# Own rows of a decoder step on eight cores: from one-hot picks out of a common layout to slices of a layout that ends with the core's own block

## The chip, the cores and the metric

The kernel runs on all eight cores of one Trainium2 chip, one program for all of them with data of its own for each core. The metric is device time in microseconds (us) of the slowest core. Cores 0 to 3 form one die, cores 4 to 7 the other.

## What is computed

One step of a two-layer decoder, for a prompt of 1024 tokens and for 8 samples of 4 tokens. Cut to what matters here:

```python
h  = rms_norm(x, g0);  u, z = split(h @ w_in)             # layer 0: pooling mixer, width 2048
for g, w in enumerate((2, 4, 8, 16)):                     # running means over w tokens, 512 channels each
    pooled[g] = (cs[t] - cs[t - w]) / min(t + 1, w) - u[g]
x += ((concat(pooled[g] @ mix[g]) * scale) * silu(z)) @ w_out
h  = rms_norm(x, g1);  q, k, v, z, f = split(h @ w_in)    # layer 1: forgetting attention, 16 heads of 64
logf = log_sigmoid(f + b);  c = cumsum(logf)
p  = softmax(q.k / 8 + c[t] - c[s]  where s <= t)         # prompt; a sample also reads 4096 cached rows
x += ((p @ v) * silu(z)) @ w_out;  y = rms_norm(x, gf)
```

Outputs are y, the last 15 rows of u, the new k, v and logf.

## The kernel before

Activations lie with channels on the 128 partitions and tokens along the free axis: `x` is 128 x 8 x 1032, 1024 prompt tokens and then the core's 4 sample tokens (and 4 of padding). Every fp32 product is made of three, of a rounded high part and a low part of each operand (`hl` holds both parts of the normed activations, `w_hi` and `w_lo` those of a weight chunk; ScalarE makes the high part, GpSimd or VectorE the low one). SyncE loads the weights in chunks into a ring of slots.

Each core does layer 0, and the keys, values and forget gates of layer 1, for all 1024 prompt tokens. Queries, gate, attention and output projection it does for its own 128 tokens ("own block", `OWN` = 132 columns with its 4 sample tokens) and for one sample, whose 32 pages of cached keys and values it gathers by indirect DMA. The program being the same on all cores, the own block stands at a different place on each, so it is picked by `choose`: eight VectorE instructions that multiply the eight blocks by a one-hot column of the constants and add them up, each waiting for the one before (`link`). Picked in this way are `own_x` (the residual), `r_own` (the norm factors), `cq_own` (the forget sums), and, between the steps of the attention, `k_own` and `v_own`, which are only outputs. A causal mask of 128 x 1024, loaded by each core, is added to the scores of every head by a bf16 product with the identity (`score_sums`).

The order within an engine is the order of the code. The stages, with the names used below:

1. Pool stage, to about 673 us: for each of four groups `u`, `z`, `m`, `o` products (`row_step`); VectorE makes the running means (`pool_tile`), and the first w - 1 tokens get their own divisor in two small instructions (L1182, L1183).
2. First value stage: `value_tile(0, j)`, j = 0 to 2, then 16 `own_tile` products, eight for q and eight for the gate. The tiles use two halves of PSUM in turn, so the third needs what `value_out(0, 0)` frees. The gates' log-sigmoid is done in between (`forget_start`, `forget_ratio`, `forget_rows`).
3. Key stage: value tiles of the other quarters with the scores of the cached keys, in eight units. For a unit, GpSimd gathers rows into `k_raw`, VectorE turns them into `kt` (`key_turn`), TensorE multiplies (`unit_scores`). `forget_sums` and `forget_queries` stand ahead of `key_turn(0)` on VectorE.
4. Keys of the prompt (`k` tiles), then the attention: per pair of heads f scores, maximum, exponential, norm, turn (`prompt_turn`), values (`prompt_values`), and beside them five value pages of the sample.
5. Tail: `out_part` with the output weights, residual, norm, store.

## Time and profile before

| | us |
|---|---|
| median of 3 runs (lowest, highest) | 1098.0 (1097.61, 1102.87) |
| profiled execution, slowest core (5) | span 1099.9 |
| spans of cores 0 to 3 | 1074.7, 1076.9, 1080.8, 1074.3 |
| spans of cores 4 to 7 | 1088.7, 1099.9, 1090.2, 1087.8 |
| TensorE, VectorE, ScalarE, GpSimd busy on core 5 | 1023.4, 608.2, 206.5, 338.8 |

The profile is of one execution, and its rows are of core 5 where no other core is named. The page gives no time of that execution beyond its span, and the span lies inside the spread of the timed runs. "PE" is TensorE, "PEld" its weight loads, "DVE" VectorE, "ACT" ScalarE, "POOL" GpSimd, "SP" SyncE. In square brackets stands how long an engine was idle before an instruction, and what ended that. The row of a stretch gives its bounds and length, the busy time of PE, PEld, DVE, ACT and POOL with the number of instructions, the granted TensorE clock as a share of full speed, the busy share of the DMA engines and the GB/s that they moved.

### The profile page before, as it was taken

What the parts mean: (1) busy time and instruction counts of PE and PEld (TensorE: products, weight loads), DVE (VectorE), ACT (ScalarE), POOL (GpSimd) and SP (SyncE); (2) the same over time, 40 slices, a digit from 0 to 9 for tenths busy, and PEclk for the clock granted to TensorE, in tenths of its full rate; (3) what the DMA queues carried; (4) which work ended last, traced back from release to release, by engine and by line L of the source; (5) the groups of instructions that cost most, each with busy time, mean ns of one, the idle gap of its engine ahead of it and who ended that gap; (6) DMA issues with size and microseconds to landing.
All of it is one profiled execution on the core that took longest, in us unless ns stands there. A gap on an engine that the chain in (4) does not pass through costs nothing.

```text
span 1099.9 us, 16293 instructions; the slowest of 8 cores (1074.3 to 1099.9 us)
## 1 busy us (share of the span) xinstructions
PE 1023.4 (93%) x7274; PEld 969.5 (88%) x7274; DVE 608.2 (55%) x815; ACT 206.5 (19%) x261; POOL 338.8 (31%) x185
## 2 busy tenths in 40 slices
PE   5799999999999999999999997885989999988896
PEld 4799999999999999999999997885989999944455
DVE  5795335582326573437682338868656422156586
ACT  5311101002111001110011125243000001033242
POOL 5521313212212212132121219254444312134343
PEclk9899999999999999999999999889999999989999
DMA  8002111102011011121111112064387511156630
GB/s 250 29 30 54 44 49 58 49 29 67 30 58 58 30 49 49 33 73 39 48 38 41 47 50 68 2 191 151 97 251 222 179 52 46 39 175 230 229 134 39
DMA packets 28253, 93.69 MB, mean 85 GB/s; under 512 B 3412, under 2 KB 4596, under 8 KB 28152
## 3 DMA queue, kind: packets, MB, share of 16 engines
q1 hardware_dynamic: 18424, 58.68, 17.0%
q0 software_dynamic: 9328, 33.84, 9.8%
q8 instruction: 57, 0.93, 0.3%
q10 hardware_dynamic: 432, 0.14, 0.1%
q14 instruction: 12, 0.10, 0.0%
HBM read 90.44 MB, written 2.20 MB: 84 GB/s over the span
## 4 chain that ended last, share of the span: by engine, by line
PE 79%; DVE 12%; issue 1%; DMA 1%; another core or an unknown queue 0%; ACT 0%; POOL 0%; DVEq 0%
PE ps L729 61%; PE ps L758 3%; PE ps L803 2%; PE ps L804 2%; PE ps L805 2%; DVE hl L1110 2%; PE ps L975 2%; PE ps L918 2%; PE ps L961 1%; PE ps L1013 1%; PE ps L839 1%; DMA k_raw<-in_cache_k,k_idx 1%; DVE x L1217 1%; DVE own_x L1289 1%; PE ps L924 1%
## 5 line engine op out<-in xcount | busy, mean ns | idle before, releaser
L512 POOL TENSOR_TENSOR w_lo<-w_raw,w_hi 128x1024 fp32r<-128x1024 f32 (+2 forms) x98 | 228.6, 2341 | 607.3 <-ACT w_hi L587 607.2
L729 PE MATMUL ps<-hl,w_hi 128*128 128x344 f32 (+1 forms) x1920 | 360.0, 323 | 22.2 <-DVE hl L1110 20.0
L729 PEld LDWEIGHTS ps<-hl,w_hi 128*128 128x128 f32 x1920 | 315.8, 191 | 24.5 <-issue 15.7
L729 PE MATMUL ps<-hl,w_lo 128*128 128x344 f32 (+1 forms) x960 | 205.4, 322 | 0.0
L587 ACT CAST w_hi<-w_raw 128x1024 fp32r<-128x1024 f32 (+2 forms) x105 | 101.3, 972 | 470.2 <-DMA w_raw<-in_weights 469.9
L729 PEld LDWEIGHTS ps<-hl,w_lo 128*128 128x128 f32 x960 | 162.5, 190 | 0.0
L1217 DVE TENSOR_TENSOR x<-x,ps 128x1032 f32<-128x1032 f32 x64 | 78.6, 1229 | 70.6 <-PE ps L729 70.2
L803 PE MATMUL ps<-w_hi,hl 128*128 128x256 f32 (+1 forms) x288 | 84.6, 294 | 9.3 <-DVE hl L1110 6.7
L729 PE MATMUL ps<-y_hi,w_hi 128*128 128x344 f32 (+1 forms) x384 | 81.4, 320 | 2.7 <-DVE t L1204 1.6
L804 PE MATMUL ps<-w_lo,hl 128*128 128x256 f32 (+1 forms) x288 | 83.1, 289 | 0.0
L805 PE MATMUL ps<-w_hi,hl 128*128 128x256 f32 (+1 forms) x288 | 83.0, 288 | 0.0
L729 PE MATMUL ps<-y_lo,w_hi 128*128 128x344 f32 (+1 forms) x384 | 81.1, 320 | 0.0
L729 PE MATMUL ps<-y_hi,w_lo 128*128 128x344 f32 (+1 forms) x384 | 81.0, 319 | 0.0
L1198 DVE TENSOR_TENSOR t<-ps,r_bc 128x1032 f32<-128x1032 f32 x16 | 19.7, 1233 | 97.6 <-PE ps L729 97.6
L729 PEld LDWEIGHTS ps<-y_hi,w_hi 128*128 128x128 f32 x384 | 63.6, 188 | 3.7 <-DVE x L1217 1.8
L803 PEld LDWEIGHTS ps<-w_hi,hl 128*128 128x128 f32 x288 | 56.0, 194 | 11.9 <-issue 5.6
L729 PEld LDWEIGHTS ps<-y_hi,w_lo 128*128 128x128 f32 x384 | 64.1, 188 | 0.0
L729 PEld LDWEIGHTS ps<-y_lo,w_hi 128*128 128x128 f32 x384 | 63.9, 188 | 0.0
L628 ACT ACTIVATE t<-t 128x1032 f32<-128x1032 f32 x16 | 17.1, 1068 | 236.8 <-DVE t L1198 236.8
L1204 DVE SCALAR_TENSOR_TENSOR t<-ps,par,t 128x1032 f32<-128x1032 f32 x16 | 20.7, 1292 | 66.3 <-PE ps L729 66.3
L805 PEld LDWEIGHTS ps<-w_hi,hl 128*128 128x128 f32 x288 | 55.9, 194 | 0.0
L804 PEld LDWEIGHTS ps<-w_lo,hl 128*128 128x128 f32 x288 | 55.9, 194 | 0.0
(221 smaller groups left out, 1337.9 us busy)
## 6 DMA issues: line engine op xcount, KB each, us to landing
w_raw<-in_weights SPq DMA_DIRECT2D x86, 512.0 KB, 3.9
x<-in_x_t SPq DMA_DIRECT2D x8, 516.0 KB, 14.1
w_raw<-in_weights SPq DMA_DIRECT2D x16, 256.0 KB, 2.6
d_sb<-decay SPq DMA_DIRECT2D x2, 512.0 KB, 6.7
w_raw<-in_weights SPq DMA_DIRECT2D x2, 408.0 KB, 3.2
out_k<-k_own SPq DMA_DIRECT2D x1, 528.0 KB, 6.5
out_y<-out_g SPq DMA_DIRECT2D x2, 264.0 KB, 2.2
mask_f<-in_mask SPq DMA_DIRECT2D x1, 512.0 KB, 8.1
```

Of the source, the lines that this page charges most:

```text
L512: nc.gpsimd.tensor_tensor(w_lo[s][:, 0:width], w_raw[s][:, 0:width], w_hi[s][:, 0:width].bitcast(F32), ALU.subtract).then_inc(pool_wl, 1)
L587: nc.scalar.copy(w_hi[s][:, 0:width], w_raw[s][:, 0:width]).then_inc(act_wh, 1)
L729: mm = nc.tensor.matmul(out, w, a[b], start=first and i == 0, stop=last and i == 2)
L758: mm = nc.tensor.matmul(ps[:, 3 * half, 0:2 * OWN], w[:, c], both[:, k, :, :].rearrange("p h t -> p (h t)"), start=k == 0 and w is w_hi[s] ...
L803: nc.tensor.matmul(out, high, w_hi[s][:, c], start=k == 0, stop=False)
L804: nc.tensor.matmul(out, high, w_lo[s][:, c], start=False, stop=False)
L805: mm = nc.tensor.matmul(out, low, w_hi[s][:, c], start=False, stop=k == KT - 1)
L918: nc.tensor.matmul(ps[:, score_bank(r) + b, :], q_t[rows, f, 0:P], k_all[rows, f, 512 * b:512 * b + 512], start=True, stop=False, tile_pos ...
L975: mm = nc.tensor.matmul(aux[HD * r:HD * r + HD, 0:P], v_sb[:, i, c:c + HD], p_t[r][:, i, :], start=i == 0, stop=i == TT - 1, tile_position ...
L1110: V.scalar_tensor_tensor(h_lo[:, k, :], x[:, k, :], par[:, W_G + KT * n + k:W_G + KT * n + k + 1], h_hi[:, k, :].bitcast(F32), ALU.mult, A ...
L1204: freed(V.scalar_tensor_tensor(thirds(t1[:, 0:T]), half_ps(TILE[key][0]), par[:, col:col + 1], thirds(t2[:, 0:T]), ALU.mult, ALU.mult), key)
L1217: freed(V.tensor_tensor(row, row, half_ps(TILE[key][0]), ALU.add), key)
```

## The change

The prompt rows of core c are laid out to end with its own block: the first (7 - c) x 128 columns of `x` are zeros, then come the 128 (c + 1) tokens up to and including its own. The own block is columns 896 to 1023 on each core, with the sample's 4 right behind. So `choose` and its uses go: `own_x` is one copy, `r_own` a slice of `r_bc`, the q and gate products read `hl` itself (two stretches of 132 columns, one of the high and one of the low part, where `own_hl` had one of 264), `cq_own` is a slice of `f_sum`, and k and v go out from `k_all` and `v_sb`. The mask is 128 x 128 and is added to the last 128 score columns alone; absent keys get a large number as a seventeenth row of the forget sums, loaded by DMA. The divisor of the first tokens is applied at the start of each of eight blocks, from a table that is neutral but for the block where the prompt starts. The log forget values are multiplied by a keep table. The constants that each core loads at the start have 322 columns instead of 217. Prompt outputs of logf are taken from every core's last block, as the others are.

```diff
-C_ID, C_OH, C_KB, C_ROW, C_HEAD = 0, 128, 136, 140, 141
+C_ID, C_KB, C_ROW, C_HEAD = 0, 128, 132, 133
+C_KEEP, C_LS, C_SEL, C_TM, C_END = 322, 322, 578, 834, 962
+def first_block(core):
+    return TT - 1 - core
-def causal(core):
-    return np.where(np.arange(SEQ)[None] > P * core + np.arange(P)[:, None], NEG, 0.0).astype(np.float32)
+def absent(core):
+    return np.where(np.arange(SEQ)[None] < P * first_block(core), -NEG, 0.0).astype(np.float32)
...
@@ sync_program
                 if CH[n] == ("g", 0, 7):
                     sp.wait_ge(pe_ns, 2)
-                    sp.dma_start(mask_f[:, :], mask).then_inc(ld_mask, 16)
+                    sp.dma_start(mask_f[:, :], consts[:, C_TM:C_END]).then_inc(ld_mask, 16)
+                    sp.dma_start(f_sum[NH:NH + 1, :], pad).then_inc(ld_pad, 16)
...
                 if CH[n] == ("w", 0, 1):
                     sp.dma_start(vs_out, vs_new[0:NQ, :]).then_inc(st_v, 16)
-                    sp.wait_ge(dve_ko, 1)
-                    sp.dma_start(k_out, k_own[:, :, :]).then_inc(st_k, 16)
-            sp.wait_ge(dve_vo, 1)
-            sp.dma_start(v_out, v_own[:, :]).then_inc(st_v, 16)
+                    sp.dma_start(v_out, v_sb[:, TT - 1, :]).then_inc(st_v, 16)
+                    wait_out(sp, ("k", 0, KT - 2))
+                    wait_out(sp, ("k", 0, KT - 1))
+                    sp.dma_start(k_out, k_all[:, :, SEQ - P:SEQ + NQ]).then_inc(st_k, 16)
@@ tensor_program
-                    pe.wait_ge(dve_ol, KT)
-                    own_tile(c, n, own_hl)
+                    own_tile(c, n, lambda k: own_rows[:, :, T * k + SEQ - P:T * k + SEQ + NQ])
...
-                nc.tensor.matmul(out, ident_b[:, :], mask_b[:, c], start=False, stop=False)
+                if b == 1:
+                    nc.tensor.matmul(out[:, 512 - P:512], ident_b[:, :], mask_b[:, :], start=False, stop=False)
@@ pool_tile
-                link(V.tensor_tensor(nxt[:, e], cur[:, e], con[:, C_INV:C_INV + w - 1], ALU.mult))
-                link(V.tensor_tensor(nxt[:, e], nxt[:, e], u_sb[:, e], ALU.subtract))
+                nxt_e, cur_e, u_e = (t[:, PAD:PAD + SEQ].rearrange("p (b t) -> p b t", t=P)[:, :, 0:w - 1] for t in (nxt, cur, u_sb))
+                link(V.scalar_tensor_tensor(nxt_e, inv_e, 1.0 / w, cur_e, ALU.max, ALU.mult))
+                link(V.tensor_tensor(nxt_e, nxt_e, u_e, ALU.subtract))
@@ forget_rows, forget_queries
-                V.scalar_tensor_tensor(A, A, 0.0, B, ALU.min, ALU.subtract).then_inc(dve_lf, 1)
+                link(V.scalar_tensor_tensor(A, A, 0.0, B, ALU.min, ALU.subtract))
+                V.tensor_tensor(lf[0][:, :, :], lf[0][:, :, :], con[:, C_KP:C_KP + NT].unsqueeze(2).to_broadcast([P, NT, NH]),
+                                ALU.mult).then_inc(dve_lf, 1)
-                choose(cq_own[:, :], lambda i: f_sum[:, P * i:P * i + P])
+                cq_own = f_sum[0:NH, SEQ - P:SEQ]
@@ after layer 0
-            for step in range(3):
-                own_columns(step)
+            V.tensor_copy(own_x[:, :, :], x[:, :, SEQ - P:SEQ + NQ]).then_inc(dve_own, 1)
             norm_factor(1)
-            for step in range(3, TT - 1):
-                own_columns(step)
             norm_row(1, ("v", 0, "t", 0))
-            own_columns(TT - 1)
...
-            own_low()
-            choose(r_own[:, 0:P], lambda i: r_bc[:, P * i:P * i + P])
@@ attention loop and its end
-                if 0 < f < KT:
-                    own_rows(2 * f)
...
-                if f == 0:
-                    own_rows(0)
-                if f < KT - 1:
-                    own_rows(2 * f + 1)
...
             gate_low(KT - 1)
-            own_rows(NH - 1)
```

On VectorE, between the end of layer 0 (the low parts `hl`) and the first output of the first value stage (`v_sb`), there stood before:

```order
L1110 SCALAR_TENSOR_TENSOR hl<-x,par,hl 128x1032 x5
L1291 TENSOR_SCALAR own_x<-x,con 128x8x128
L1289 SCALAR_TENSOR_TENSOR own_x<-x,con,own_x 128x8x128 x2
L1116 TENSOR_SCALAR r_col<-ps 128x8
...
L1289 SCALAR_TENSOR_TENSOR own_x<-x,con,own_x 128x8x128 x4
L1125 COPY r_bc<-ps 128x512
L1126 COPY r_bc<-ps 128x8
L1289 SCALAR_TENSOR_TENSOR own_x<-x,con,own_x 128x8x128
L1394 MEMSET lf_163 128x16
L1395 COPY own_x<-x 128x8x4
L1303 TENSOR_SCALAR v_sb<-ps,r_col 128x256
```

and now, in the same place:

```order
L1113 SCALAR_TENSOR_TENSOR hl<-x,par,hl 128x1032 x5
L1372 COPY own_x<-x 128x1056
L1119 TENSOR_SCALAR r_col<-ps 128x8
L1120 TENSOR_SCALAR r_col<-ps 8x1
L1122 RECIPROCAL r_col<-r_col 128x9
L1128 COPY r_bc<-ps 128x512
L1129 COPY r_bc<-ps 128x8
L1376 MEMSET lf_158 128x16
L1298 TENSOR_SCALAR v_sb<-ps,r_col 128x256
```

Nine instructions have become one, and none is left between the norm factors `r_bc` and the values but a memset.

On TensorE, in the scores of a pair of heads in the attention (L918 the products of q and k, L924 the mask, L925 the forget sums), there stood before:

```order
L918 MATMUL ps<-k_all,q_t 128x512 x2
L924 MATMUL ps<-mask_b,ident_b 128x512
L925 MATMUL ps<-ckq,st_all 128x512
L924 MATMUL ps<-mask_b,ident_b 128x512
L925 MATMUL ps<-ckq,st_all 128x512
L918 MATMUL ps<-k_all,q_t 128x512 x2
L924 MATMUL ps<-mask_b,ident_b 128x512
L925 MATMUL ps<-ckq,st_all 128x512
L924 MATMUL ps<-mask_b,ident_b 128x512
L925 MATMUL ps<-ckq,st_all 128x512
```

and now:

```order
L920 MATMUL ps<-k_all,q_t 128x512 x2
L928 MATMUL ps<-ckq,st_all 128x512 x2
L920 MATMUL ps<-k_all,q_t 128x512 x2
L927 MATMUL ps<-mask_b,ident_b 128x128
L928 MATMUL ps<-ckq,st_all 128x512
L927 MATMUL ps<-mask_b,ident_b 128x128
L928 MATMUL ps<-ckq,st_all 128x512
```

Two of the four mask products are gone, and the other two have 128 columns instead of 512.

On SyncE, from the sample's values (`out_vs`) to the last stores, there stood before:

```order
L490 DMA out_vs<-vs_new 4x1024
L492 DMA out_k<-k_own 128x1056
L458 DMA w_raw_92<-in_weights 128x1024
...
L458 DMA w_raw_143<-in_weights 128x1024
L494 DMA out_v<-v_own 128x1024
L497 DMA out_y<-out_g 128x528 x2
```

and now:

```order
L495 DMA out_vs<-vs_new 4x1024
L496 DMA out_v<-v_sb 128x1024
L499 DMA out_k<-k_all 1024x1x132
L462 DMA w_raw_91<-in_weights 128x1024
...
L462 DMA w_raw_139<-in_weights 128x1024
L502 DMA out_y<-out_g 128x528 x2
```

The store of v has moved ahead of the last six weight chunks, and the store of k waits for the last key tile and not for picked rows; it has 1024 rows of 132 numbers instead of 128 rows of 1056.

## Rows read from the trace of the kernel before

**Rows 1.** The page: header, busy time, granted clock in slices, chain by engine

```profile
span 1099.9 us, 16293 instructions; the slowest of 8 cores (1074.3 to 1099.9 us)
...
PE 1023.4 (93%) x7274; PEld 969.5 (88%) x7274; DVE 608.2 (55%) x815; ACT 206.5 (19%) x261; POOL 338.8 (31%) x185
...
PEclk9899999999999999999999999889999999989999
...
PE 79%; DVE 12%; issue 1%; DMA 1%; another core or an unknown queue 0%; ACT 0%; POOL 0%; DVEq 0%
```

**Rows 2.** Score products L918, ns min/median/max, first to last start; core 0, core 5

```profile
L918 PE MATMUL ps<-k_all,q_t x64: 589/641/693, 952.9 to 1030.3; 64*128 64x512 f32 x64
...
L918 PE MATMUL ps<-k_all,q_t x64: 586/693/1220, 961.6 to 1059.7; 64*128 64x512 f32 x64
```

**Rows 3.** Pool stage: timelines (start, us), and a group (busy us, mean ns)

```profile
566.88 0.17 DVE L1182 TENSOR_TENSOR t<-t,con 128x15 f32<-128x15 f32 x1
...
569.51 0.71 PE L729 MATMUL ps<-po_hi,w_hi 128*128 128x344 f32 x3 [0.91 <-issue]
...
L1289 DVE SCALAR_TENSOR_TENSOR r_own<-r_bc,con,r_own 128x128 f32<-128x128 f32 x7 | 2.5, 352 | 0.2
```

**Rows 4.** First value stage: a group, timelines, and one stretch of 5 us

```profile
L1289 DVE SCALAR_TENSOR_TENSOR own_x<-x,con,own_x 128x1024 f32<-128x1024 f32 x7 | 10.4, 1486 | 0.3
...
704.31 2.11 DVE L1395 COPY own_x<-x 128x32 f32<-128x32 f32 x1
...
708.20 0.39 PE L803 MATMUL ps<-w_hi,hl 128*128 128x272 f32 x1 [2.23 <-DVE lf L1307]
...
710.00:715.00 5.00, 5.00 (x31) 5.00 (x31) 4.71 (x17) 0.00 (x0) 0.00 (x0) 0.69 0.03 2
```

**Rows 5.** Key stage: timelines of VectorE and TensorE

```profile
786.56 6.66 DVE L1289 SCALAR_TENSOR_TENSOR cq_own<-f_sum,con,cq_own 16x128 f32<-16x128 f32 x7
...
794.87 4.62 DVE L1451 STREAM_TRANSPOSE kt<-k_raw 128x1024 f32<-128x1024 f32 x4
...
799.55 1.53 PE L839 MATMUL ps<-kt,q_bd 128*32 128x128 f32 x42 [0.54 <-DVE kt L1451]
...
813.27 1.50 PE L839 MATMUL ps<-kt,q_bd 128*32 128x128 f32 x46 [1.50 <-DVE kt L1451]
```

**Rows 6.** Attention, one pair of heads: timelines of TensorE and its weight loads

```profile
1020.49 0.39 PE L924 MATMUL ps<-mask_b,ident_b 128*128 128x512 bf16 x1
...
1020.95 0.39 PE L924 MATMUL ps<-mask_b,ident_b 128*128 128x512 bf16 x1
...
1020.49 0.20 PEld L925 LDWEIGHTS ps<-ckq,st_all 128*128 128x128 f32 x1
```

**Rows 7.** First pairs of heads: timelines of VectorE and TensorE

```profile
976.63 0.75 DVE L1291 TENSOR_SCALAR k_own<-k_all,con 128x1024 f32<-128x1024 f32 x1
...
979.47 1.11 PE L961 MATMUL ps<-con,p_p 128*128 128x128 f32 x4 [2.05 <-DVE p_t L1525]
...
982.52 0.69 PE L998 MATMUL ps<-con,s_sb 128*128 128x128 f32 x2 [1.08 <-DVE p_t L1525]
```

**Rows 8.** Tail: timelines of VectorE and TensorE

```profile
1075.65 3.39 DVE L1289 SCALAR_TENSOR_TENSOR v_own<-v_sb,con,v_own 128x1024 f32<-128x1024 f32 x1
...
1079.95 0.36 PE L758 MATMUL ps<-y_own,w_hi 128*128 128x264 f32 x1 [2.68 <-DVE own_x L1621]
```

**Rows 9.** A DMA issue (KB, us to landing), and two stretches of core 5

```profile
out_k<-k_own SPq DMA_DIRECT2D x1, 528.0 KB, 6.5
...
970.00:980.00 10.00, 6.83 (x27) 3.26 (x28) 5.50 (x14) 4.18 (x8) 1.33 (x2) 0.97 0.86 288
980.00:990.00 10.00, 8.92 (x91) 6.64 (x89) 6.49 (x9) 3.37 (x6) 1.87 (x2) 0.69 0.11 8
```

**Rows 10.** Waits from 961 to 1073 us (total, times, longest)

```profile
PE ps L975 <- issue: 5.8, 12, 1.1
...
DVE s_sb L1499 <- remote: 4.7, 1, 4.7
```

107 lines of the change are left out of this document (38 added, 69 removed).

## The prediction

> **What bounds the kernel now.** I read the page first. TensorE is busy for 1023.4 of 1099.9 us, and the chain that ended last is 79% TensorE and 12% VectorE [rows 1]. So a saving counts where TensorE waits for VectorE, or where TensorE itself does the work that goes. VectorE is busy for 608.2 us, so most of what it is spared is worth nothing by itself. The clock line reads 9 nearly everywhere: full speed with short dips.
>
> Then I read the timelines, stage by stage, for idle time ahead of TensorE's instructions. In the pool stage there is almost none; the one place that this change touches is the first `m` tile of the last group, 0.91 us, where VectorE's last low part had just ended [rows 3]. In the first value stage TensorE waits 2.23 us for the first value output [rows 4]. In the key stage it waits 0.54 and 1.50 us for `kt` [rows 5]. Between the first pairs of heads it waits 2.05 and 1.08 us for a turned half that VectorE copies [rows 7], and in the tail 2.68 us for the residual [rows 8]. In each of these places VectorE was doing picks just before. In the rest of the attention TensorE has no such waits, so there its own mask products are the price.
>
> Last I compared cores. Core 0 has its first and last score products 77 us apart (952.9 to 1030.3), core 5 98 us (961.6 to 1059.7) [rows 2], and on core 5 the sequencers of TensorE and VectorE stand still for 5.8 and 4.7 us with no releaser in the program [rows 10]. That is why core 5 ends last, and nothing in the change aims at it.
>
> **The change part by part.**
>
> *Pool stage: a loss.* L1182 and L1183 worked on 15 columns in the last group at 0.17 us each; now they work on 8 x 15 = 120. The nearest row is the pick of `r_own` with 128 columns, 0.35 us [rows 3]. That is 0.18 us more for each of the two. Three tiles of the group come in one piece on VectorE ahead of the waiting `m` tile, so 3 x 2 x 0.18 = 1.1 us go on the path. The groups with 1, 3 and 7 columns gain at most 8 to 56 columns and TensorE's work covers them. Bounds: 0 (if the length is hidden in the fixed cost) and 2.2 (if three-dimensional operands cost double).
>
> *First value stage: a gain.* The picks of `own_x` are seven at 1.49 us and a first one, then a copy at 2.11 us for the sample's columns [rows 4]. The last pick and that copy, 3.6 us by those rows, stand between the norm factors and the first value output. TensorE waited 2.23 us, less than they take, so the whole wait goes. Behind it the clock is 0.69 between 710 and 715 us [rows 4], a mix of 1.2 and 2.4 GHz: 31% of 5 us, halved work, is 1.6 us lost. The dip follows the idle gap and I take it to go with it. Together 3.8 us; bounds 2.2 (the dip stays) and 3.8. `own_low`, the eight ScalarE copies and `r_own` came while TensorE did the third value tile and were hidden; they are worth nothing. The q and gate products keep 264 columns in two pieces; no row shows a price for the split, and I take 0, with up to 0.01 us for each of 256 products, 2.5 us, as the bad end.
>
> *Gates.* The keep table adds a multiply of 144 columns to `forget_rows`, at 0.35 us by the `r_own` row [rows 3]. TensorE waits for VectorE there, so it counts in full; caught by GpSimd, as the 2.11 us copy was, it could cost 2.1.
>
> *Key stage: a gain.* The picks of `cq_own` took 6.66 us and the first `key_turn` began 1.7 us after them [rows 5]. TensorE's waits there sum to 2.0 us. The turn can't begin before the gathered rows are there, so VectorE will not get all of 6.66, but 2.0 is far less than that: gain 2.0, bounds 0.5 and 2.0.
>
> *First pairs of heads: a gain.* The picks of `k_own` (0.75 us and then 1.3 us each) stand right ahead of the copies for which TensorE waits 2.05 and 1.08 us [rows 7]. Gain 3.1; bounds 1.0 and 3.1, since a core whose sequencers don't stall has smaller waits.
>
> *Masks: a gain on TensorE.* Two mask products follow each other by 0.46 us with a product of `ckq` between them, so each takes 0.23 us of the queue [rows 6]. Two of four go for each of 8 pairs: 8 x 2 x 0.23 = 3.7 us. The other two have 128 columns, but the next weights take 0.20 us to load behind them [rows 6], so I take only 0.03 us each off: 0.5 us. Sum 4.2 us; bounds 3.7 and, if nothing holds up the short ones and they take a quarter of their time, 3.7 + 16 x 0.17 = 6.4. The Trainium skill, "TensorE: Matmul & The Clock Gate", section "Back-to-back issue gap", gives about 81 ns between products of 128 columns. By that page the short masks would save 0.15 us each, 2.4 us in all, and the sum of this part would be 6.1 us. It is given there for streams of equal products, and the load in this trace is twice as long as that, so the row decides.
>
> *Tail: a gain.* The last pick of `v_own` took 3.39 us right ahead of the residual, and TensorE waited 2.68 us for that [rows 8]. Gain 2.7; bounds 2.0 and 2.7.
>
> *Moved stores.* The store of k took 6.5 us to land for 528 KB; that of v is as large. Both now start at about 962 us, with the first eight value pages. At the 288 GB/s of 970 to 980 us, 1.04 MB takes 3.7 us. On core 5 the next stretch moves 8 GB/s [rows 9], so the pages had landed early and the delay is hidden. On a core where the pages are used at once it costs up to 3.7 us, but those end 20 us earlier. I take 0.4 us. The mask's load is 448 KB smaller; nothing waited for it.
>
> Sum: gains 3.8 + 2.0 + 3.1 + 4.2 + 2.7 = 15.8; losses 1.1 + 0.35 + 0.4 = 1.9; net 13.9 us. From the profiled execution's 1099.9 that gives 1086.0. Its span is 1.9 above the median of the runs, 1098.0, so the time to expect is 1098.0 - 13.9 = 1084.
>
> One rule would spoil the first value stage. Suppose GpSimd, which makes low weight parts just then, holds up VectorE's value outputs as it did the copy of 2.11 us [rows 4]. The first output would end some 2 us later, and of the 3.8 us only 1.8 would be left, so the sum would be 1086. The outputs read PSUM and not SBUF, unlike that copy, so I give this a small share of the cases below. The Trainium skill, "SBUF — State Buffer", section "SBUF: two separate sides", calls the port pair of VectorE and GpSimd an exclusive lock that the loser waits out.
>
> **The rivals.** A measurement of this kernel can tell about 0.5%, 5.5 us, from no change.
>
> *A, the sum holds on the slowest core (chance 0.52).* 1079 to 1090, likeliest 1084.
>
> *B, the stalls take back the attention's part (0.2).* If core 5's sequencers are what paces it between the pairs, fewer masks and picks let TensorE run into the same stalls earlier. Then of 3.1 + 4.2 us nothing is left: 1084 + 7.3 = 1091. For it: 5.8 us of such stalls on TensorE [rows 10]. Against it: they are a twelfth of the 98 us.
>
> *C, more than the sum (0.1).* The short masks take a quarter of their time (2.2 us more), and VectorE's shorter program meets its 4.7 us stall at a place that TensorE does not wait for: 1084 - 2.2 - 4.7 = 1077.
>
> *D, the moved stores make it slower (0.07).* They join the value pages on the same DMA engines, and a sequencer that waits for its next instructions behind them stands still longer. The price is a stretch like the 21 us by which core 5's attention is longer than core 0's [rows 2]: 1084 + 21 = 1105. It decides from 19.4 us on, where the time passes 1103.5; one more stall of 4.7 us does not.
>
> *E, no change to be told (0.11).* All low bounds together, 2.2 + 0.5 + 1.0 + 3.7 + 2.0 = 9.4 us, against losses of 2.2 + 2.1 + 2.5 = 6.8 and one page's delay of 0.4: 1096.
>
> **How the numbers follow.** A, B and C lie below 1092.5 and make 0.82, of which I move 0.01 to no change for B's upper side: faster 0.81, same 0.12, slower 0.07. The time is A's, 1084. The range leaves out D and E's upper half: 1076 to 1095.
>
> **What the profile of the changed kernel would show.** The wait of 2.23 us in the first value stage gone and no clock below 1 behind it; first `kt` turn about 3 to 6 us sooner behind the forget sums; the two waits between the first pairs gone; 16 mask products of 128 columns, and a pair of heads about 0.5 us shorter on a core without stalls; `w` products without the wait of 2.7 us; the last group's `m` tile waiting 2.0 instead of 0.9 us. The prediction is wrong if the die with the long attention stalls more or less than before, or if a pair of heads doesn't get shorter.

## The result, and the profile of the changed kernel

The changed kernel takes 1095.2 us (median of 14 executions, lowest 1092.8); the kernel before, executed beside it, 1101.9 us. The ratio is 0.9951, with a 95% interval of 0.9930 to 0.9971: a gain of 5.4 us, surely there, and just at the size that this measurement can tell. I had forecast 13.9 us and a range that ended at 1095.

The page of the profiled execution (1095.7 us; slowest core 1), header, busy time, clock and chain, against [rows 1]:

```profile
span 1093.9 us, 16188 instructions; the slowest of 8 cores (1061.7 to 1093.9 us)
PE 1023.8 (94%) x7258; PEld 973.1 (89%) x7258; DVE 568.3 (52%) x766; ACT 204.0 (19%) x253; POOL 329.9 (30%) x185
PEclk9899999999999999999999999698999999989898
PE 83%; DVE 9%; issue 1%; ACT 1%; another core or an unknown queue 1%; DVEq 0%
```

VectorE lost 40 us of work and 49 instructions; TensorE lost 16 instructions and no busy time. The chain moved from VectorE to TensorE (12 to 9%, 79 to 83%).

The cores by die, in the same execution:

```profile
die 0 (median of its cores): 1086.3 us, clock 0.974
die 1 (median of its cores): 1070.7 us, clock 0.980
```

Now die 0 is the longer one; in the profile of before it was die 1. Which die it is goes with the chip: the experiments ran in four series on four chips, and in every execution behind the ratios below, of whatever kernel, the longer die was die 0 on two of the chips and die 1 on the other two. So from here on I compare the longer die with the longer and the shorter with the shorter. In the timed executions (means over a die's cores) the longer die went from 1092.1 to 1087.9 us, 4.2 us, and the shorter from 1078.2 to 1070.2 us, 8.0 us. The cores of before are those of the next series; three more series have it within 0.5 us of these. The kernel's time is that of the longer die, so almost half of what the shorter die gained is not in it.

Score products of cores 1 and 5 (ns min/median/max, first to last start), against [rows 2]:

```profile
L920 PE MATMUL ps<-k_all,q_t x64: 589/693/1220, 958.7 to 1053.5; 64*128 64x512 f32 x64
```
```profile
L920 PE MATMUL ps<-k_all,q_t x64: 589/641/694, 956.8 to 1031.8; 64*128 64x512 f32 x64
```

Core 5 of the shorter die needs 75 us, core 1 of the longer one 95. The stalls of [rows 10] are still on the longer die; on core 1 in the attention (total, times, longest):

```profile
ACT p_t L667 <- remote: 10.8, 2, 7.6
DVE p_t L1504 <- remote: 9.1, 1, 9.1
PE ps L978 <- issue: 4.6, 7, 1.1
DVE s_sb L1478 <- remote: 4.3, 1, 4.3
PE ps L964 <- issue: 4.3, 8, 0.9
```

("remote" is a wait ended by another core or by a queue that the profile does not tell, "issue" idle time in which the engine waited for nothing that it shows.) No core of the shorter die has a "remote" wait there, nor an "issue" wait of TensorE. On the longer die TensorE's "issue" waits were 2.2 to 6.0 us a core in the kernel before and are 5.3 to 8.8 us now.

Four places of the changed kernel, against [rows 5, 7, 8, 9]: the first key turn (core 5, it began 14.0 us behind the transposed gates, before 15.4); the first turn of the prompt that waits on core 1, for the normed row now and no longer for VectorE's copy; the first product of the third output tile of the tail (core 5), without the wait of 2.68 us; and the store of k, whose landing the profile could not match.

```profile
792.03 4.62 DVE L1430 STREAM_TRANSPOSE kt<-k_raw 128x1024 f32<-128x1024 f32 x4
```
```profile
973.31 1.25 PE L964 MATMUL ps<-con,p_p 128*128 128x128 f32 x8 [1.49 <-DVE p_p L1500]
```
```profile
1051.90 0.34 PE L759 MATMUL ps<-y_own,w_hi 128*128 128x264 f32 x1
```
```profile
out_k<-k_all SPq DMA_DIRECT2D x1, 528.0 KB
```

One thing has to be known for the table below: executions in which some cores ran at a lower granted clock, 13 us longer and more, are left out of ratios and die columns but not of the medians, and of `paired`, whose profiled execution had four cores at 0.81 in the key stage, that were five of seven.

### The profile page after: what moved, and what is told of

It is laid out like the page before. It is cut to its first block, busy times and chain, and to the rows that moved or that the text cites. A ratio compares the mean times of both kernels' runs of the same rounds, so it can differ in the third digit from the quotient of the medians.

```text
span 1093.9 us, 16188 instructions; the slowest of 8 cores (1061.7 to 1093.9 us)
## 1 busy us (share of the span) xinstructions
PE 1023.8 (94%) x7258; PEld 973.1 (89%) x7258; DVE 568.3 (52%) x766; ACT 204.0 (19%) x253; POOL 329.9 (30%) x185
## 4 chain that ended last, share of the span: by engine, by line
PE 83%; DVE 9%; issue 1%; ACT 1%; another core or an unknown queue 1%; DVEq 0%
PE ps L730 62%; PE ps L759 3%; PE ps L806 3%; PE ps L807 3%; PE ps L808 3%; DVE hl L1113 2%; PE ps L920 2%; PE ps L842 1%; PE ps L978 1%; PE ps L1016 1%; PE ps L964 1%; PE ps L928 1%; DVE x L1221 1%; DVE pp_nm L1493 1%
## 5 line engine op out<-in xcount | busy, mean ns | idle before, releaser
L517 POOL TENSOR_TENSOR w_lo<-w_raw,w_hi 128x1024 fp32r<-128x1024 f32 (+2 forms) x98 | 222.3, 2277 | 608.2 <-ACT w_hi L592 608.0
L633 ACT ACTIVATE t<-t 128x1032 f32<-128x1032 f32 x16 | 17.1, 1067 | 229.8 <-DVE t L1202 229.8
```

The costliest lines, as they stand in the source:

```text
L517: nc.gpsimd.tensor_tensor(w_lo[s][:, 0:width], w_raw[s][:, 0:width], w_hi[s][:, 0:width].bitcast(F32), ALU.subtract).then_inc(pool_wl, 1)
```

## Experiments

All are edits of the changed kernel where nothing else is said. Ratios are against the kernel before, executed on the same chip. The die columns are means over cores and executions.

| kernel | median us | ratio (95%) | longer die | shorter die |
|---|---|---|---|---|
| changed | 1095.2 | 0.9951 (0.9930 to 0.9971) | 1087.9 | 1070.2 |
| own_picks | 1095.9 | 0.9967 (0.9939 to 0.9996) | 1088.9 | 1069.8 |
| cq_picks | 1098.4 | 0.9977 (0.9949 to 1.0006) | 1090.1 | 1071.6 |
| kv_picks | 1092.9 | 0.9927 (0.9903 to 0.9951) | 1085.5 | 1071.6 |
| kv_no_tail | 1091.0 | 0.9896 (0.9846 to 0.9945) | 1085.2 | 1069.6 |
| full_masks | 1097.8 | 0.9975 (0.9950 to 1.0000) | 1088.6 | 1072.5 |
| late_stores | 1094.1 | 0.9937 (0.9907 to 0.9968) | 1086.5 | 1068.6 |
| quarter_pages | 1091.7 | 0.9901 (0.9867 to 0.9935) | 1085.3 | 1068.1 |
| quarter_pages_masks | 1095.6 | 0.9955 (0.9922 to 0.9989) | 1088.1 | 1072.6 |
| half_pages | 1078.9 | 0.9799 (0.9764 to 0.9835) | 1072.1 | 1069.4 |
| spread | 1087.9 | 0.9880 (0.9844 to 0.9917) | 1082.3 | 1075.9 |
| spread_masks | 1093.1 | 0.9922 (0.9893 to 0.9951) | 1085.4 | 1080.9 |
| paired | 1102.0 | 0.9869 (0.9818 to 0.9920) | 1079.8 | 1061.8 |
| paired_spread | 1079.8 | 0.9811 (0.9780 to 0.9843) | 1074.6 | 1069.5 |
| before_spread | 1100.1 | 0.9997 (0.9975 to 1.0019) | 1093.7 | 1086.0 |
| before_paired_spread | 1101.6 | 1.0006 (0.9982 to 1.0030) | 1095.1 | 1087.5 |

**The picks of the first value stage, put back.**

```diff
-            V.tensor_copy(own_x[:, :, :], x[:, :, SEQ - P:SEQ + NQ]).then_inc(dve_own, 1)
+            for step in range(3):
+                own_columns(step)
             norm_factor(1)
+            for step in range(3, TT - 1):
+                own_columns(step)
             norm_row(1, ("v", 0, "t", 0))
+            own_columns(TT - 1)
```

> The changed kernel with the eight picks and the sample copy of own_x put back at their old places on VectorE (the picks multiply by 0 and, for the last block, by 1, so the values stay the same). Nothing else of the change is undone. Theory W, as the prediction had it: the first value stage, from the first value product to the first q product, gets 3.8 us longer on every core, and so does the kernel. Theory C: in this stage TensorE is paced by its own slow clock behind the waits for the low parts of hl, and the picks show only where the clock came back early: a core whose clock is at half speed for about 20 us there stays at 45 us from first value to first q product, a core with about 10 us of it goes from 41 to 43 or 44; the mean of the eight cores rises by 0.5 to 2 us, and the kernel by less than 2 us. The first value output comes 2 to 3 us later under both theories.

Measured: 1095.9, within the error of the changed kernel. From first value to first q product the eight cores take 44.3 us on the mean; in eleven profiles without the picks (88 cores) 43.0, in the kernel before 43.9. So the picks cost 1.2 us by these means, with some 0.7 us of error from the spread of eight cores, and not 3.8: theory C. The first value output did come later (on core 1 33.9 us behind the first value product instead of 30.5), and q did not.

Stretches of core 5 of the changed kernel (columns as in [rows 4]) show why:

```profile
680.00:685.00 5.00, 3.25 (x14) 2.68 (x14) 5.00 (x3) 0.29 (x1) 4.86 (x3) 0.53 0.00 0
685.00:690.00 5.00, 3.99 (x17) 3.70 (x17) 4.78 (x3) 0.00 (x0) 1.86 (x1) 0.50 0.01 3
690.00:695.00 5.00, 5.00 (x26) 5.00 (x24) 0.00 (x0) 0.00 (x0) 0.00 (x0) 0.50 0.00 0
695.00:700.00 5.00, 5.00 (x24) 4.96 (x24) 0.43 (x3) 0.21 (x1) 0.00 (x0) 0.50 0.00 0
700.00:705.00 5.00, 5.00 (x38) 4.86 (x38) 2.08 (x8) 2.31 (x3) 0.69 (x1) 0.92 0.00 0
```

Core 1 has the same picture. These are its waits on TensorE just before:

```profile
679.68 0.36 PE L806 MATMUL ps<-w_hi,hl 128*128 128x272 f32 x1 [2.06 <-DVE hl L1113]
681.89 0.60 PE L806 MATMUL ps<-w_hi,hl 128*128 128x272 f32 x1 [0.84 <-DVE hl L1113]
685.22 0.60 PE L806 MATMUL ps<-w_hi,hl 128*128 128x272 f32 x1 [0.92 <-DVE hl L1113]
688.64 0.57 PE L806 MATMUL ps<-w_hi,hl 128*128 128x272 f32 x1 [1.01 <-DVE hl L1113]
```

TensorE waits four times for the low parts of `hl`, falls to half speed (0.50, that is 1.2 of 2.4 GHz) and stays there until 700 us, busy all the while from 690 on. The sum of squares, the spreading and the second value tile run at half speed, so the value outputs are early and nobody needs them yet. In this profile the half speed lasted 20 us on five cores (45 us for the stage) and 10 to 14 us on three (41 to 42 us).

All cores sorted by how long this half speed lasted tell more than the means (length of the stage in us, number of cores in brackets; without the picks the changed kernel and its ten variants with the old order, with them `own_picks`, the kernel before and `before_spread`):

| half speed, us | without the picks | with the picks |
|---|---|---|
| 7 to 10 | 40.9 (30) | 45.0 (10), all with a wait of 2.23 us for the value output |
| 14 | 42.3 (19) | 43.0 (10), no such wait |
| 17 to 20 | 45.0 (39) | 45.1 (4, all of `own_picks`), no such wait |

Where the clock came back early, the picks cost some 4 us, the 3.8 that I had forecast; elsewhere they cost under 1 us or nothing. Only three of the eight cores of the profile before were of that kind. And the changed kernel has half speed for 17 to 20 us on 39 of 88 cores, the kernel before (16 cores of two profiles) on none. The picks are not what keeps it short, since `own_picks` has it on four of eight; why it lasts longer after the change stays open.

**Value tiles in turns.** If the waits for `hl` and their half clock are the bound, work that needs no late chunk should be put there: the first chunks of the second value tile.

```diff
-                    value_tile(g, 0, ready=lambda k: pe.wait_ge(dve_h, KT + k + 1))
-                    norm_sum(1)
-                    value_tile(g, 1, then=lambda: norm_spread(1, ("v", 0, "t", 0)))
+            PAIRED = [(0, 0), (0, 1), (0, 2), (0, 3), (1, 0), (1, 1), (0, 4), (1, 2), (0, 5), (1, 3), (0, 6), (1, 4),
+                      (0, 7), (1, 5), (1, 6), (1, 7)]
...
+                    for j, k in PAIRED[:-2]:
...
+                        value_step(g, j, k)
+                        if (j, k) == (0, KT - 1):
+                            norm_sum(1)
+                    norm_spread(1, ("v", 0, "t", 0))
```

> The changed kernel with another order of TensorE's products in the first value stage: the first and the second value tile are made in turns, chunk by chunk, so that the products of the second tile stand where TensorE waits for the low parts of hl; the sum of squares comes behind the last chunk of the first tile as before, and the spreading of the norm factors ahead of the last two chunks of the second tile. Theory C (TensorE's idle stretches of 4.8 us and the half clock that follows them are what the stage loses): no wait above 1 us, a stretch at half clock of at most 7 us, first value to first q product 36 to 40 us instead of 41 to 45, and the kernel 4 to 8 us faster than the changed one, 1087 to 1091. Theory W (the norm factors' chain on VectorE paces the stage): the idle time moves behind the second tile, the stage stays within 1.5 us of 45, and the kernel within 2 us of the changed one.

The stage is 35.5 to 35.9 us on every core, 7.3 us less than 43.0. Two stretches of core 5:

```profile
680.00:685.00 5.00, 5.00 (x32) 5.00 (x32) 5.00 (x3) 0.00 (x0) 4.86 (x2) 0.75 0.01 3
685.00:690.00 5.00, 5.00 (x42) 5.00 (x41) 3.75 (x3) 0.00 (x0) 0.83 (x1) 1.00 0.00 0
```

One wait of 2.0 us is left, against theory C's "no wait above 1 us", and one short dip. The executions behind the ratio took 1082.3 and 1087.5.

**The picks of the attention, all sixteen, and fifteen without the one ahead of the residual.**

```diff
+                if 0 < f < KT:
+                    own_rows_out(2 * f)
...
+            gate_low(KT - 1)
+            own_rows_out(NH - 1)
```

> The changed kernel with the picks of k_own and v_own put back between the steps of the attention and ahead of the residual, where they stood before; the stores stay as they are. Theory W: attention 3.1 us longer and tail (first to third output tile) 2.7 us longer, together 5.8 us on the slowest core. Theory S (stalls pace the attention of the slower die): the tail is 2.7 to 3 us longer on all cores, the attention from first score to last value product 2 to 3 us longer on the faster die and within 1 us, up or down, on the slower die, so the kernel is 2.5 to 3.5 us slower.

> The changed kernel with fifteen of the sixteen picks of k_own and v_own put back in the attention, and without the last one ahead of the residual. The kernel with all sixteen was not slower than the changed kernel: 2.4 us shorter on the slower die and 1.4 us longer on the faster one, by the means of the cores. Theory T (the tail pick costs its 2.1 us, and the picks between the pairs save some 4 us on the slower die by making its stalls meet waits): slower die 4 to 5 us shorter than in the changed kernel, faster die within 1 us, kernel at 1089 to 1091. Theory N (the difference of the sixteen is chance): slower die within 1 us of the changed kernel or longer by up to 3.1 us, kernel at 1094 to 1098.

With all sixteen the kernel is not slower, 1092.9. The tail part shows: from the last value product to the third output tile 7.2 us instead of 5.1, so 2.1 us (7.8 in the kernel before: 2.7). The attention part doesn't. The shorter die's attention (first score to last value product) is 88.5 us against 88.2, the longer one's 101.4 against 104.4. Without the tail pick the longer die is 2.7 us shorter than in the changed kernel (some 1.3 us of error), between what theory T (4 to 5) and theory N (none) said. So the waits of [rows 7] were not 3.1 us to be had at the end of the attention. TensorE's "issue" waits on the longer die are 2.5 to 5.6 us a core with the sixteen picks and 5.3 to 8.8 without. The table behind `half_pages` shows where the gain was and where it went.

**The masks.**

```diff
-                if b == 1:
-                    nc.tensor.matmul(out[:, 512 - P:512], ident_b[:, :], mask_b[:, :], start=False, stop=False)
+                nc.tensor.matmul(out, ident_b[:, :], mask_b[:, c], start=False, stop=False)
```

> The changed kernel with four mask products of 512 columns per pair of heads again (the first 896 columns of the mask are zeros); picks stay away. Theory W: 16 whole mask products at 0.23 us and 16 made longer by 0.03 us, so 4.2 us more on every core between the first score and the last value product, and 4.2 us more in the kernel. Theory S: 2 to 4.2 us on the faster die, but less than 1.5 us on the slower die, whose TensorE waits for instructions anyway. The short mask products of the changed kernel are then worth 0.03 us each by W; if the mask products' distance to the next product shows 0.10 us or less for 128 columns in the changed kernel, this part should be 6.4 us instead.

VectorE also fills the zero columns of the mask, once. Shorter die 2.3 us longer, longer die 0.7 (errors some 0.5 and 1.0): theory S. TensorE's queue for one pair of heads, core 5: first the kernel before (the first group of masks is in [rows 6]; here are what follows it, the start of the second group and what follows that), then the changed one:

```profile
1021.50 1.13 PE L918 MATMUL ps<-k_all,q_t 64*128 64x512 f32 x4
1022.57 0.39 PE L924 MATMUL ps<-mask_b,ident_b 128*128 128x512 bf16 x1
1023.50 0.71 PE L961 MATMUL ps<-con,p_p 128*128 128x128 f32 x5
```

```profile
990.50 1.13 PE L920 MATMUL ps<-k_all,q_t 64*128 64x512 f32 x4
991.56 0.74 PE L928 MATMUL ps<-ckq,st_all 128*128 128x512 f32 x2
992.23 1.13 PE L920 MATMUL ps<-k_all,q_t 64*128 64x512 f32 x4
993.29 0.23 PE L927 MATMUL ps<-mask_b,ident_b 128*128 128x128 bf16 x1
993.33 0.48 PE L928 MATMUL ps<-ckq,st_all 128*128 128x512 f32 x1
993.65 0.23 PE L927 MATMUL ps<-mask_b,ident_b 128*128 128x128 bf16 x1
993.69 0.48 PE L928 MATMUL ps<-ckq,st_all 128*128 128x512 f32 x1
994.01 1.04 PE L964 MATMUL ps<-con,p_p 128*128 128x128 f32 x8
```

From start to start, a group of two masks and two products of the forget sums took 1.01 us (1020.49 to 1021.50) and 0.93 (1022.57 to 1023.50). Now the group without masks takes 0.67 and that with two short ones 0.72, together 1.39 instead of 1.94: 0.55 us a pair. Over all heads such groups take 15.5 to 15.8 us on cores 0 to 3 of the kernel before and 11.6 to 11.7 on cores 4 to 7 of the changed one, some 4.1 us less, as my 4.2, but by another split. Two whole masks gone are worth 0.34 us in the first group, so 0.17 each and not 0.23; two short for two whole ones are worth 0.21 in the second, so 0.10 each and not 0.03. My price per whole mask was half of the 0.46 us from one mask to the next, and more than half of that belongs to the product between them.

**What stalls the longer die.** First the bytes:

```diff
-                pool.indirect_dma_start(v_pg[:, p % VR, :], None, v_rows,
+                pool.indirect_dma_start(v_pg[:, p % VR, 0:256], None, quarter_rows,
```

> The changed kernel with the sample's value pages loaded as 128 rows of 1 KB instead of 4 KB each, so a quarter of the bytes by the same number of requests; it reads other rows of the cache than the reference asks for, and its page products use them, so the sample's output is not the reference's. Instructions and their order are the same. Theory S (the engines of the slower die wait for their own next instructions because these come over DMA engines that the page loads keep full): the stalls of ScalarE and VectorE without a releaser in the program, 8 to 16 us and 8 to 13 us a core on the slower die, fall below 3 us, and the slower die's time from first score to last value product falls from 104 to 88 to 92 us, the faster die's stays at 86 to 89; the kernel takes 1076 to 1082. Theory L (the slower die is slower in itself, whatever the load): both dies stay within 2 us of the changed kernel, 104 and 88, and the kernel at 1093 to 1096.

> The kernel of the quarter pages (a quarter of the page bytes, from other rows, so the sample's output is not the reference's) with four mask products of 512 columns per pair of heads again. With whole pages these products made the cores of the faster die 2.3 us longer and those of the slower die 0.7 us. Theory S (the stalls take the masks' gain back): without the stalls both dies are longer by the same 2.3 to 4.2 us than the kernel of the quarter pages without these products. Theory L: the slower die again shows less than 1 us.

With a quarter of the page bytes the longer die's attention went from 104.4 to 100.9 us only, still 14 above the shorter one's 86.5, and the "remote" and "issue" waits stayed. Theory S, in the form that full DMA engines hold up the instructions, falls: 3.5 of the 16 us between the dies are theirs. The masks put back there cost the longer die 2.8 us and the shorter 4.5, where they had cost 0.7 and 2.3, which rules out theory L and all but fits theory S (2.3 to 4.2 on both). But the masks cost each die 2.1 to 2.2 us more here than with whole pages, though the shorter die has no stalls, and the longer one shows 1.6 to 1.7 us less than the shorter in both. So that the stalls take the masks' gain is not shown by this.

Then the run of short products. TensorE of core 1, the end of one:

```profile
992.62 1.52 PE L978 MATMUL ps<-p_t,v_sb 128*64 128x128 f32 x22
994.63 0.38 PE L978 MATMUL ps<-p_t,v_sb 128*64 128x128 f32 x3 [0.49 <-issue]
996.11 0.45 PE L978 MATMUL ps<-p_t,v_sb 128*64 128x128 f32 x4 [1.09 <-issue]
996.87 0.27 PE L978 MATMUL ps<-p_t,v_sb 128*64 128x128 f32 x1 [0.32 <-issue]
997.60 0.43 PE L978 MATMUL ps<-p_t,v_sb 128*64 128x128 f32 x2 [0.46 <-issue]
```

After a run of page products, turns and value products, the products start one to four records at a time, 0.73 to 1.48 us from one group to the next. (An fp32 product shows as two records here, a bf16 product as one, and the counts of the rows are of records.) `spread` puts four of a pair's five pages between its score products:

```diff
                     for r in range(2):
                         score_products(f, r, b)
+                    for p in pages[2 * b:2 * b + 1]:
+                        sample_page(p)
                     for r in range(2):
                         score_sums(f, r, b)
+                    for p in pages[2 * b + 1:2 * b + 2]:
+                        sample_page(p)
```

> The changed kernel with the sample's page products in another place: of the five pages of a pair of heads four are put between the score products (one behind each group of two), one stays behind the second turn. The same instructions, nothing left out. In the changed kernel 40 page products, 8 turns of the sample and 32 value products follow each other in some 5 us, and behind such a run TensorE of the slower die stands still for 0.5 to 1.1 us at a time, each 1.49 us behind the last, without a releaser. Theory I (that die's TensorE gets its instructions at a limited rate, and only runs of short products are faster than that): the stalls without a releaser on TensorE fall from 5 to 9 us a core to below 3, the slower die's time from first score to last value product falls from 104 by 4 to 8 us, the faster die's stays within 1.5 us of 88, and the kernel is at 1087 to 1091. Theory L (that die waits as long wherever the products stand): slower die within 2 us, kernel 1093 to 1097.

> The changed kernel without the second and fourth of the four products of every value page but the first and the last, so half of the sample's page sums are left out; loads and all else as they are. Theory I: the faster die gains only the queue time of 60 page products, each of which shows as two records of 0.057 us, 6 to 7 us; the slower die gains that and the stalls behind the shorter runs, together 9 to 14 us from first score to last value product. Theory L: both dies gain the same 6 to 7 us.

Both speak for theory I on the longer die. `spread` is at 1087.9, 7 us better, and the longer die's attention at 100.1; TensorE's waits for "issue" there are 0.8 to 2.8 us a core instead of 5.3 to 8.8. On core 5 of `spread`:

```profile
ACT p_t L667 <- remote: 16.2, 3, 6.5
DVE p_t L1508 <- remote: 10.4, 2, 6.4
PE ps L1005 <- issue: 2.4, 1, 2.4
```

The waits of ScalarE and VectorE remain. And the shorter die pays: its attention goes from 88.2 to 93.0 us, where theory I said within 1.5. `half_pages` takes away half of the page products:

```diff
-                for j in range(4):
+                for j in range(4) if p in (0, PAGES - 1) else range(0, 4, 2):
```

The shorter die's attention falls by 2.7 us (85.5), less than either theory said, the longer one's by 15.5 (88.9). Most of the difference between the dies goes with 60 products. The waits of ScalarE and VectorE for "remote" are longer in `half_pages` than in the changed kernel (12.6 to 20.2 us a core on the longer die against 8.6 to 16.3, and 9.4 to 16.3 against 8.2 to 13.3), and TensorE's for "issue" are at most 0.8: so it is not the former that make that die longer.

Where in the attention the time goes: us from the first score product to the last value product of a pair of heads, means of a die's four cores, one profile each.

| kernel | shorter die, pair 1 | 2 | 6 | 8 | longer die, pair 1 | 2 | 6 | 8 |
|---|---|---|---|---|---|---|---|---|
| before | 18.6 | 32.5 | 73.7 | 90.8 | 23.2 | 39.1 | 88.1 | 105.0 |
| changed | 17.1 | 31.7 | 70.7 | 88.2 | 19.4 | 36.0 | 87.6 | 104.4 |
| kv_picks | 18.9 | 32.2 | 71.2 | 88.5 | 23.0 | 38.5 | 84.5 | 101.4 |
| half_pages | 17.1 | 30.8 | 69.7 | 85.5 | 18.7 | 31.9 | 72.1 | 88.9 |
| spread | 17.1 | 31.2 | 75.3 | 93.0 | 19.0 | 36.4 | 81.0 | 100.1 |

Three things can be read from it. First, the gain at the first pair was real: without the picks it ends 3.6 us sooner on the longer die and 1.8 on the shorter (`kv_picks` against changed), and 3.8 and 1.5 sooner than in the kernel before. By pair 6 the longer die has lost it: pairs 2 to 6 take 68.2 us there without the picks, 61.5 with them, 64.9 in the kernel before (67.4 to 69.3 in four more profiles without them, 62.1 in `kv_no_tail`). Second, from pair 2 to pair 6, where five pages go with each pair, the longer die needs 12.9 us a pair and the shorter 9.8; in the last two pairs, with two pages in all, they need about the same (16.8 and 17.5 us). With half of the page products the longer die is at 10.1 a pair. Third, `spread` brings both dies to 11.0 or 11.2 a pair, a gain for the one and a loss for the other.

**The stores and the picks of the key stage.** In `late_stores` the two stores stand behind the last value product:

```diff
+            wait_out(sp, ("k", 0, KT - 1))
+            sp.wait_ge(pe_pvp, KT)
+            sp.dma_start(v_out, v_sb[:, TT - 1, :]).then_inc(st_v, 16)
+            sp.dma_start(k_out, k_all[:, :, SEQ - P:SEQ + NQ]).then_inc(st_k, 16)
```

> The changed kernel with the stores of k and v issued after the last value product instead of beside the first value pages; all else is the same. Theory of the prediction: the moved stores cost 0.4 us, so this kernel is within 0.5 us of the changed one. Theory D: they join the value pages just where the slower die's engines wait for instructions, and that costs several us: the slower die's time from first score to last value product falls by 2 to 5 us from 104, the faster die's stays within 1 us of 88, and the kernel is 2 to 5 us faster than the changed one. If the last stores, now in the tail, show up instead, the time behind the last value product grows by up to 4 us on both dies.

Issued late, the stores save 1 us of the kernel, within its error, and 1.4 and 1.6 us of the two dies. The longer die's attention stays at 104.4 us, so theory D falls; the shorter die's is 85.2 in the one profile. I had put 0.4 us.

```diff
-                cq_own = f_sum[0:NH, SEQ - P:SEQ]
+                choose(cq_own[:, :], lambda i: f_sum[0:NH, P * i:P * i + P])
```

> The changed kernel with the eight picks of the forget sums of the own block put back ahead of the first key turn. Theory W of the prediction: the first score product comes 2.0 us later behind the transposed forget gates than in the changed kernel (179.1 us there on the mean of the cores), so 181.1. Rival: the picks are hidden by the gather of the first key rows, and the distance stays within 0.7 us of 179.1. The time from the transposed gates to the first key turn should go from 14.0 to at least 15.4 us under the first.

From the transposed forget gates to the first score product 180.9 us, 2.1 more than in the kernels without the picks; to the first key turn 15.4 instead of 14.0. The key term is as forecast.

**Both orders together, the masks, and the whole change once the limits are moved.** These kernels join the edits above; the last two apply them to the kernel before.

> The first and second value tile made in turns, chunk by chunk, together with the page products spread between the score products; nothing left out. If the two savings are of different stages they add up: first value to first q product 36 us, attention as in the kernel with spread pages. By theory I the kernel is at 1078 to 1083 in executions in which no core falls to the 0.81 clock in the key stage; by theory L at 1083 to 1087. In five of seven executions the kernel with value tiles in turns alone had cores at 0.81 there, 15 us longer; whether that comes from the turns shows here again.

1079.8, 21 us faster than the kernel before by the ratio, the best of the kernels that leave nothing out, as theory I had it. The savings of the two stages add up.

> The changed kernel with page products spread between the score products and, in addition, four mask products of 512 columns per pair of heads again. Reference: the spread kernel alone, 1087.8, its dies 1075.9 and 1082.3. Theory I (the limited supply of instructions took the masks' gain back on the slower die; without its stalls the masks cost the same everywhere): both dies get 2.3 to 3.6 us longer, and the kernel is at 1090 to 1091.5. Rival: the slower die still shows less than 1 us, kernel within 1 us of 1087.8.

> The kernel before the change with the page products spread between the score products, nothing left out. Theory I: its slower die gains about 5 us as the changed one's did, 1087 or so, and the kernel is at 1094 to 1097; the change is then worth 6 to 9 us against the changed kernel with spread pages (1087.8). If the change is worth its forecast as soon as the supply is no bound: 1100 to 1102. If the old kernel gains more by the spreading than the changed one, its picks and masks had been hidden there: 1088 to 1092.

> The kernel before the change with both orders: the first two value tiles in turns, and the page products spread. Reference: the changed kernel with both, 1079.0. With the value tiles in turns TensorE is done with them early, so the last pick of own_x and the sample copy stand fully on the path: the stage from first value to first q product should be 3 to 5 us longer than the 35.6 us of the changed kernel, instead of 1 us as with the old order. Then the whole change is worth 3 to 5 there, 2.1 in the key stage, 2.5 in the tail and 2 to 3 by the masks, 10 to 13 us, and this kernel is at 1089 to 1092. Rival: the change stays worth 5 to 6 us whatever the order, 1084 to 1085.

With spread pages the masks cost the longer die 3.1 us instead of 0.7, the shorter one 5.0 instead of 2.3, and the kernel 5.2. Theory I had 2.3 to 3.6 on both. As with the quarter pages the cost rose on both dies, and the longer one still shows 1.9 us less. The old kernel gains nothing by spread pages, nor by both orders, while the changed one goes to 1087.9 and 1079.8. `before_spread` is where its second branch put it (1100 to 1102); `before_paired_spread` is 10 us above its forecast and 17 above the rival's. So the change is worth 12 us with the one order and 22 us with both, which is more than my sum of 13.9 with both. By stages, from the two profiles with both orders: first value stage 44.9 against 35.6 us, transposed gates to first score 181.7 against 178.9, attention of the longer die 107.4 against 98.5, last value product to third output tile 7.3 against 5.0. In the first value stage VectorE is the bound once TensorE is not; `own_picks`, then the old kernel with both orders, core 1:

```profile
697.79 3.93 DVE L1295 SCALAR_TENSOR_TENSOR own_x<-x,none,own_x 128x1024 f32<-128x1024 f32 x3
703.48 1.29 DVE L1295 SCALAR_TENSOR_TENSOR own_x<-x,ones,own_x 128x1024 f32<-128x1024 f32 x1
```
```profile
701.84 2.38 DVE L1323 SCALAR_TENSOR_TENSOR own_x<-x,con,own_x 128x1024 f32<-128x1024 f32 x1
704.39 2.06 DVE L1429 COPY own_x<-x 128x32 f32<-128x32 f32 x1
```
```profile
PE ps L824 <- DVE lf L1341: 7.5, 1, 7.5
```

In `own_picks` the norm factors came late and four picks, of which the row shows the last three, filled a gap. In the old kernel with both orders the picks and the copy hold up the value output, and TensorE waits 7.5 us for it (last fence: total, times, longest), with 10 us of half speed on every core that begin in this wait.

## Why the prediction was wrong, point by point

The steps that failed are two gains: "first value stage, 3.8", of which some 1.2 came, because most cores did not have the wait that was to go, and, on the die that sets the time, "first pairs of heads, 3.1" with "masks, 4.2", of which nothing and 0.7 came, because that die lost in pairs 2 to 6 what it had gained. For both I carried what one core's trace shows in one place through to the end of the kernel on all cores.

- *First value stage, 3.8 forecast, 1.2 measured.* The wait of 2.23 us did go. But I read it on core 5 alone, where the clock had come back early, and there my price holds: 45.0 us with the picks, 40.9 without. On five of the eight cores of the kernel before, core 1 among them, TensorE never waits for the value output:

```profile
PE ps L803 <- DVE hl L1110: 5.5, 3, 2.0
```

  Wait and half clock stand in for each other: a core that runs the second tile slowly has no wait. The dip behind the wait went with it, as forecast. But the dip that counts for the other cores follows the waits for `hl` some 25 us earlier, which I left out and which was longer after the change on 39 of 88 cores.
- *First pairs, 3.1 forecast, none left at the end of the attention.* The gain was there at pair 1, 3.6 us on the longer die, and was gone by pair 6. That it stays was the step that failed: pairs 2 to 6 of that die are not paced by VectorE's picks, and with the picks gone they took longer (68.2 us against 61.5 with them). My lower bound of 1.0 excluded this.
- *Masks, 4.2 forecast.* The queue gave 4.1 us, and that is luck: I had the whole masks 0.06 us too dear and the saving of the short ones 0.07 us too small, and the two errors cancel. Of it 2.3 us arrived on the shorter die and 0.7 on the longer one. The Trainium skill, "TensorE: Matmul & The Clock Gate", section "Back-to-back issue gap", gives about 81 ns for products of 128 columns. By that page a short mask was to save 0.15 us; it saved 0.10, so the page was nearer than my 0.03, but the sum of 6.1 us by it was further off than mine.
- *Key stage, 2.0 forecast, 2.1 measured.* Right, though the turn came 1.4 us sooner and not 3 to 6: the rest is later in the stage.
- *Tail, 2.7 forecast, 2.7 measured in the stage, 2.1 by the experiment.* Right.
- *Pool stage, a loss of 1.1.* The two small instructions take 0.28 us instead of 0.17, and the `m` tile waits 1.56 us instead of 0.91 [rows 3], and so, within 0.1, on every core of both profiles; 0.65 us:

```profile
567.20 0.28 DVE L1186 SCALAR_TENSOR_TENSOR t<-con,t 128x120 f32<-128x120 f32 x1
570.04 0.71 PE L730 MATMUL ps<-po_hi,w_hi 128*128 128x344 f32 x3 [1.56 <-issue]
```
- *Stores, 0.4; 1 measured. Keep multiply, 0.35, too small to be seen:* from the first q product to the transposed gates 59.8 us before and after, each the mean of at least 24 cores.
- *GpSimd holding up the value outputs.* It did not happen. The outputs read PSUM and took 0.48 us each while GpSimd worked from 704.30 us on:

```profile
704.30 4.76 POOL L517 TENSOR_TENSOR w_lo<-w_raw,w_hi 128x1024 fp32r<-128x1024 f32 x2 [17.44 <-ACT w_hi L592]
```

  The copy of `own_x`, which reads SBUF, took 2.13 us at that place in `own_picks`, with GpSimd at work from 704.15 us on, while the copy of 1056 columns of the changed kernel, with GpSimd idle, took 0.70. The rule of the Trainium skill, "SBUF — State Buffer", section "SBUF: two separate sides" (VectorE and GpSimd share a port pair that one of them holds at a time), fits the two copies.

```profile
704.94 2.13 DVE L1396 COPY own_x<-x 128x32 f32<-128x32 f32 x1
```
```profile
689.62 0.70 DVE L1372 COPY own_x<-x 128x1056 f32<-128x1056 f32 x1
```

The terms as measured on the longer die, without the first pairs: 1.2 + 2.1 + 2.1 + 0.7 - 0.65 - 1 = 4.5 us, against 4.2 between the means of that die and 5.4 in the kernel's time. But this is no proof of the parts: with the first pairs, where the picks put back made that die 2.7 us shorter, the sum is 1.8, and several terms have an error of some 1 us.

Rival B, "the stalls take back the attention's part", is what happened on the longer die: the gain of pair 1 went in pairs 2 to 6, and TensorE's "issue" waits grew from 2.2 to 6.0 us a core to 5.3 to 8.8. I gave it 0.2, because 5.8 us of stalls were "a twelfth of the 98 us"; they are a seventeenth, and the measure should have been that one die was 15 to 20 us longer than the other with the same instructions.

What is shown: the half clock behind the waits for `hl` bounds the first value stage (two kernels that fill the waits), and page products in one run bound the longer die's attention (`half_pages`, `spread`). That this is a limited supply of instructions is an inference from the pattern of the waits. Why that die has it, how picks shorten its pairs, why the half clock lasted longer after the change, and what the waits of ScalarE and VectorE there are, stays open.

## What to carry to other kernels

Before a wait is booked as a gain, look for it on all cores: if some have the same stage length without it, something else bounds them, here a slow clock behind an earlier wait. A gain read at one place is booked only when it is still there at the end of the stage. When one group of cores is longer with the same program, cost every edit on that group, and find what it waits for before anything else. An edit worth 5 us under one bound was worth 22 once two reorderings had moved the bound, so try such edits together.

## What the runs showed of the hardware

- TensorE at half clock stayed there for 10 or 20 us with the same program and nearly the same waits before it (cores 6 and 5 of the changed kernel), though on core 5 it was busy from 690 us on. Of 88 cores 39 had 17 to 20 us.
- Which die is longer with one program on all cores goes with the chip: the same on each of four chips for every kernel, by 14 to 19 us between the means of the dies where all page products of a pair follow each other in one run.
- On the longer die, runs of some 80 records of short products ended in stops of 0.3 to 1.1 us; on the other there were none. 60 products (120 records) fewer took 15.5 us from the one die's attention and 2.7 from the other's.
- Between fp32 products of 512 columns, bf16 products of 512 columns took 0.17 us each of TensorE's queue (1.01 less 0.67, halved), and 128 columns instead of 512 saved 0.10 us each (0.93 less 0.72, halved).
- The same change was worth 5, 12 and 22 us under three orders of TensorE's products.
